# Expert weights fetched as one 2 MB transfer per chunk instead of two 1 MB halves

## The diff under test

The two halves of an expert chunk become one transfer of the whole slot. The weights are laid out in HBM so that a chunk is contiguous and gives each partition one run of 16 KB. SyncE waits until both halves of the chunk 8 before are used. The landing is counted on the first of the slot's two semaphores, and TensorE waits on that one for either half inside the expert loop. The transfers for the 19 chunks before the experts stay in halves. TensorE still counts `half_used` up after each half.

The waits of the opening round call `wait_half` with the round given too (0), so they take the new branch.

```diff
         def wait_half(eng, n, hf, it=None):
 
             landed = 16 * (n // RING + 1)
-            eng.wait_ge(half_in[n % RING][hf], landed if it is None else it * (16 * EPB * CPE // RING) + landed)
+            if it is None:
+                eng.wait_ge(half_in[n % RING][hf], landed)
+            else:
+                eng.wait_ge(half_in[n % RING][0], it * (16 * EPB * CPE // RING) + landed)
...
                 for e in range(EPB):
                     for j in range(CPE):
                         n = PRE + CPE * e + j
-                        for hf in range(2):
-
-                            sp.wait_ge(half_used, it * (2 * EPB * CPE) + (2 * (n - RING) + hf + 1))
-                            sp.dma_start(ring[:, n % RING, hf * HT:(hf + 1) * HT].rearrange("p k n -> p (k n)"),
-                                         w_experts[bass.ds((p * EPB + e) * (2 * CPE) + (2 * j + hf), 1)
-                                                   ].rearrange("a p n -> p (a n)")
-                                         ).then_inc(half_in[n % RING][hf], 16)
+                        sp.wait_ge(half_used, it * (2 * EPB * CPE) + (2 * (n - RING) + 2))
+                        sp.dma_start(ring[:, n % RING].rearrange("p k n -> p (k n)"),
+                                     w_experts[bass.ds((p * EPB + e) * CPE + j, 1)].rearrange("a p n -> p (a n)")
+                                     ).then_inc(half_in[n % RING][0], 16)
...
-    w_experts = np.empty((NE, CPE, 2, P, HT * CW), np.float32)
-    w_experts[:, 0:4] = blocks(np.asarray(w_gate_up)[0])
-    w_experts[:, 4:CPE] = blocks(np.asarray(w_down)[0])
+    w_experts = np.empty((NE, CPE, P, KT, CW), np.float32)
+    w_experts[:, 0:4] = np.asarray(w_gate_up)[0].reshape(NE, KT, P, 4, CW).transpose(0, 3, 2, 1, 4)
+    w_experts[:, 4:CPE] = np.asarray(w_down)[0].reshape(NE, KT, P, 2, CW).transpose(0, 3, 2, 1, 4)
```

More of the change, by code:

```diff
@@ L1205 @@
         "w_router": np.asarray(w_router)[0], "b_router": np.asarray(b_router)[0],
-        "w_experts": w_experts.reshape(NE * CPE * 2, P, HT * CW), "b_gate_up": np.asarray(b_gate_up)[0],
+        "w_experts": w_experts.reshape(NE * CPE, P, KT * CW), "b_gate_up": np.asarray(b_gate_up)[0],
         "b_down": np.asarray(b_down)[0], "g_final": np.asarray(g_final),
```

## What the kernel has to compute

```python
def moe_ffn(h, w_router, b_router, w_gate_up, b_gate_up, w_down, b_down):
    ...
    for e in range(N_EXPERTS):
        gu = t @ w_gate_up[e] + b_gate_up[e]          # 1024 -> 2048
        g = jnp.minimum(gu[:, :D_FF], SWIGLU_LIMIT)
        u = jnp.clip(gu[:, D_FF:], -SWIGLU_LIMIT, SWIGLU_LIMIT)
        y = ((u + 1) * (g * jax.nn.sigmoid(SWIGLU_ALPHA * g))) @ w_down[e] + b_down[e]
        out = out + combine[:, e:e + 1] * y
```

## Where the time went without the edit

| | before |
|---|---|
| time, median of 3 | 1130.78 us (1129.35 to 1133.99) |
| profiled execution, its own time | 1132.33 us |
| its span | 1130.6 us |
| PE busy | 1014.2 us (90%) |
| PE weight load busy | 656.4 us (58%) |
| DVE busy | 319.5 us (28%) |
| ACT busy | 142.4 us (13%) |
| moved over the span | 450.05 MB, mean 398 GB/s |
| expert transfers | 384, 1024 KB each, median 26.2 us from issue to landing |

### Its profile

The page is one execution under the profiler, slowest core; times in us unless marked ns, Lnnn a source line. Parts: engine busy times, 40 slices in busy tenths (PEclk is TensorE's granted clock), DMA queues, the critical chain, the costliest instruction groups (busy, mean ns, idle before and its releaser), DMA issues.

```text
span 1130.6 us, 19785 instructions
## 1 busy us (share of the span) xinstructions
PE 1014.2 (90%) x8006; PEld 656.4 (58%) x8006; DVE 319.5 (28%) x856; ACT 142.4 (13%) x285; POOL 12.5 (1%) x18
## 2 busy tenths in 40 slices
PE   5998989999999999999999898989898898989995
PEld 1767537656665656565656464656555565646562
DVE  1578844312121212121213121212122122212133
ACT  2103652000100010001000100010000000010002
POOL 0020000000000000000000000000000000000000
PEclk9899997999999999999999999999999999999998
DMA  9999962999999999999999999999999999999993
GB/s 375 404 416 411 420 195 109 421 421 384 414 421 421 420 422 422 422 422 422 422 422 422 421 422 422 422 421 422 422 423 422 422 422 422 422 422 422 422 421 142
DMA packets 66375, 450.05 MB, mean 398 GB/s; under 512 B 8566, under 2 KB 10920, under 8 KB 12488
## 3 DMA queue, kind: packets, MB, share of 16 engines
q1 hardware_dynamic: 65744, 447.57, 95.9%
q10 hardware_dynamic: 456, 1.52, 0.5%
q0 software_dynamic: 144, 0.52, 0.1%
HBM read 448.52 MB, written 1.07 MB: 398 GB/s over the span
## 4 chain that ended last, share of the span: by engine, by line
PE 48%; SPq 30%; DMA 12%; DVE 4%; issue 3%; ACT 2%; POOLq 0%; POOL 0%; ACTq 0%; DVEq 0%
SPq L309 29%; PE bank L1079 21%; PE bank L1144 10%; DMA ring<-w_experts 9%; PE bank L844 4%; PE bank L1046 4%; PE bank L1054 3%; DMA ring<-w_head 2%; PE bank L896 1%; DMA late<-b_gate_up 1%; PE bank L1132 1%; DVE ring L525 1%; ACT late L486 1%; PE bank L1075 1%; PE bank L967 1%
## 5 line engine op out<-in xcount | busy, mean ns | idle before, releaser
L1079 PE MATMUL bank<-ring,late 128*64 128x256 f32 x4096 | 470.3, 380 | 7.7 <-DMA ring<-w_experts 7.7
L1079 PEld LDWEIGHTS bank<-ring,late 128*64 128x64 f32 x4096 | 284.9, 137 | 153.5 <-DMA ring<-w_experts 12.9
L1144 PE MATMUL bank<-ring,late 128*64 128x256 f32 x2048 | 230.1, 381 | 23.5 <-ACT late L486 22.0
L1144 PEld LDWEIGHTS bank<-ring,late 128*64 128x64 f32 x2048 | 143.4, 137 | 103.2 <-ACT late L486 29.6
L755 DVE COPY late<-bank 64x512 f32<-64x512 f32 x32 | 21.9, 683 | 246.0 <-PE bank L1144 246.0
L743 DVE TENSOR_SCALAR late<-bank 128x256 f32<-128x256 f32 x64 | 27.2, 425 | 209.1 <-PE bank L1079 209.1
L736 DVE TENSOR_SCALAR late<-bank 128x512 f32<-128x512 f32 x32 | 22.1, 692 | 219.3 <-PE bank L1079 219.3
L1046 PEld LDWEIGHTS bank<-late,xn_rows 128*128 128x128 f32 x544 | 64.0, 197 | 7.2 <-issue 6.2
L1046 PE MATMUL bank<-late,xn_rows 128*128 128x128 f32 x544 | 67.2, 283 | 0.9 <-DVE late L700 0.9
L1054 PE MATMUL bank<-late 128*128 128x512 f32 x128 | 63.5, 641 | 3.2 <-issue 3.2
L480 ACT ACTIVATE late<-late 128x512 f32<-128x512 f32 x32 | 20.2, 632 | 307.9 <-DVE late L736 307.9
(11 more groups left out here) (158 smaller groups left out, 480.9 us busy)
## 6 DMA issues: line engine op xcount, KB each, us to landing
ring<-w_experts SPq DMA_DIRECT2D x384, 1024.0 KB, 26.2
ring<-w_head SPq DMA_DIRECT2D x36, 1024.0 KB, 19.5
late<-bias_lines SPq DMA_DIRECT2D x1, 2048.0 KB, 31.4
x_rows<-x SPq DMA_DIRECT2D x2, 512.0 KB, 4.6
gates<-b_ada_row SPq DMA_DIRECT2D x2, 512.0 KB, 18.1
ring<-w_kv SPq DMA_DIRECT2D x2, 512.0 KB, 17.4
out<-xn_rows SPq DMA_DIRECT2D x2, 512.0 KB, 2.6
late<-b_gate_up ACTq DMA_DIRECT2D x3, 256.0 KB, 8.7
```

The costliest lines, as they stand in the source:

```text
L1079: last = pe.matmul(to[half * SLOTS:(half + 1) * SLOTS, c * QW:(c + 1) * QW], xT_e[:, e // 2 % 2, k, odd * SLOTS:(odd + 1) * SLOTS], ring[: ...
L1144: last = pe.matmul(Y[rows * SLOTS:(rows + 1) * SLOTS, c * QW:(c + 1) * QW], actT[:, blk * P + part * SLOTS:blk * P + (part + 1) * SLOTS], ...
```

## Expected

The prediction took the DMA transfer rate to bound the kernel from about 190 us on, plus the two edges. It summed 1131 + 3.6 for the edges - 6 for half the fixed packet time = 1128 us, range 1119 to 1137.

## Timing with the edit

The edit saved 1.3% of the run time.

The changed kernel takes 1118.53 us in the median (1116.69 to 1119.33, 4 runs), the kernel before 1131.91 us (1129.35 to 1133.99, 4 runs). By these medians it is 13.4 us faster, about 1.2%. The measured ratio is 0.987, with an interval of 0.9855 to 0.9886, that is 13 to 16 us.

What follows compares the result with a forecast made beforehand.

Steps and rivals of the forecast that it cites:

- The transfers set the pace: From about 190 us on, DMA share 0.96 to 1.01 at 422 GB/s; PE has some 8% in hand.
- The fixed time was put at 7 ns a packet: In the DMA queues, sized from 20 to 80 us: 9 packets fewer save 65 ns of every 4.97 us.
- About half of the fixed time coming back: Expert stream, the likeliest case: 6 us less, giving 1128 us; within 0.5% had chance 0.54.
- the full return: Expert stream: all the fixed time of the packets saved comes back, 1.3% or 12 us of 920, giving 1122.4 us.
- Plus 3.6 us at the two edges: Stream restart and kernel end: PE finishes or waits for a whole chunk, not half, 1.8 us later at each.
- The way to slower: Just after the restart: late frees run the queue dry in three early expert pairs, 1140 us; slower had chance 0.10.

Runs made afterwards that it cites:

- The run with half the closing packets: The changed kernel with the earlier HBM layout, one 2 MB transfer per chunk in 8 KB runs and waits by chunk: 1133.2 us against 1133.24 us for the kernel before.

## Review

### Why the prediction was wrong

The kernel became 13.4 us faster, because each run of 16 KB travels as one packet and every large packet costs a DMA engine a fixed 9.4 ns that nothing hides. (Run in HBM and packet are one piece here, and no run tells whose price it is.) In the transfer-bound part an engine now handles 8 large packets per 2 MB chunk instead of 16, so a chunk takes 4.897 us and not 4.972 us. With the 8 KB runs put back alone (still one transfer of 2 MB, still waits by chunk) the kernel took 1133.2 us, against 1133.24 us for the kernel before beside it, so the whole gain hangs on the run length; with the runs cut to 4 KB in the kernel before it took 1158.68 us. Two terms of the prediction were sized wrong, both to the slow side: the share of the fixed time that comes back, and the two edges.

Point by point:

- **The transfers set the pace: right.** The DMA share is 1.01 before and after, and TensorE waits for data in both. The time followed the rate: 185 chunks of 75 ns are 13.9 us, against 13.4 us by the medians and 13 to 16 us by the interval.
- **The fixed time was put at 7 ns a packet, from a stretch of small packets near the start: right in kind, too small for the large ones.** The two steps of run length gave 9.4 and 9.3 ns. The prediction took 310 ns for each 8 KB packet of that stretch, which is its time at 422 GB/s and so holds its own fixed time already. With bytes at 435 GB/s, the rate that the three run lengths point to, the same stretch (60 us on 16 engines, 960 us of engine time) leaves 47 us for 5417 packets, an estimate of 8.7 ns each. The prediction also counted the small closing packet of each transfer as one that pays. It pays nothing that shows: with one closing packet fewer per 2 MB and 8 KB runs, 295.24 MB passed in 700 us, against 295.26 MB. So the saving is 8 times 9.4 = 75 ns per chunk, and not 9 times 7, some 65 ns. The Trainium skill, "DMA: Bandwidth & Descriptors", section "Why small descriptors are slow (HBM only)", states a fixed overhead of about 3 cycles for every packet. Its section "Where 436 GB/s comes from" has the fabric at 850 MHz; if the cycles are those of the fabric, that is an estimate of 3.5 ns. The runs agree that there is such a cost and put it at 9.4 ns, and the measurement decides. For transfers issued by GpSimd, the same page of the Trainium skill calls the bubble of a semaphore write about one cycle, in "Anatomy of one DMA — SWDGE (gpsimd) path". The run with half the closing packets, whose transfers SyncE issues, agrees.
- **"About half of the fixed time coming back": this step failed.** The prediction had 12 us for the full return and took 6, for fear that large packets overlap their fixed part with data. They don't: all of it came back, and it was 13.9 us. The engines were full before and after (share 1.01), and 9.4 ns from 16 KB to 8 KB runs and 9.3 ns from 8 KB to 4 KB leave no sign of an overlap. This term alone moves 1128 us to 1120 us.
- **Plus 3.6 us at the two edges: right as delays, too much in the time.** Both edges are there in the profiles. The restart, with one whole chunk to finish and not a half: data flow again 3 us after the first product of the experts starts before, and 4.6 us after it in the changed kernel. The end, with 32 products left and not 16: from the last landing to the end of the products it is 1.94 us before and 3.68 us after. But with the coarser waits alone, both halves on one count, the kernel took 1133.2 us, against 1133.28 us beside it (ratio 1.0005, 0.999 to 1.0021): 0.6 us, at most 2.4. In that run and in the kernel before alike the stream falls short again between 260 and 290 us (301 and 306 GB/s in 260 to 265 us), after TensorE has run products that free no slot from 246.8 to 257.9 us. That this second hole absorbs the delay at the restart was argued, not tried; the delay at the end it cannot absorb, but that one fits inside the 2.4 us. In the profile of the changed kernel the second hole is missing and both delays are there in full, so there they cost some 3.4 us and the missing hole gave back 2.0 us.
- **The way to slower, a queue that runs dry more often with late frees: did not happen.** In 200 to 300 us 40.86 MB passed before, 40.65 MB with the coarser waits alone, and 42.34 MB in the changed kernel.

With the measured terms the sum is 1131.9 - 13.9 + 0.6 = 1118.6 us, and 1118.53 us was measured. That it meets to 0.1 us is luck, since neither kernel's time is known that well and the clock plays in too. The four runs of the changed kernel had a mean granted clock of 0.983 to 0.986. Of 30 later runs of the kernel before, which had 0.978 to 0.985, the seven at 0.983 and above had a median of 1131.0 us, about 2 us less than all 30. At a like clock the change is thus worth some 12.5 us, which is the rate less one to two us of edges, and about 2 us more go with the higher clock. Whether the change keeps the clock up, or four runs met it by chance, is open.

### What to carry to other kernels

Where the DMA engines are full and move less than the most they could, count the packets of one engine: each large packet has a fixed price (9.4 ns here), so a layout in HBM that gives each partition a run twice as long halves that price per byte, and more bytes per transfer at the same run length buys nothing. Compare the delay by coarser waits with where the pacing engine is idle anyway. When an experiment adds waits to a long loop, look at the instruction queue before its time is read as the price of waiting.

### What the runs showed of the hardware

- A packet of 16 KB takes 4.897 us / 8 = 612 ns of an engine, two of 8 KB 621.5 ns, four of 4 KB 640 ns. Taking 9.4 ns off each leaves the same time per byte, at which 16 engines would move 435 GB/s (2.097 MB in 4.897 - 0.075 us, an estimate). The Trainium skill, "DMA: Bandwidth & Descriptors", section "Where 436 GB/s comes from", has 435.2 GB/s as the ceiling of the ports; the three run lengths agree, since they point to it.
- Transfers to 64 partitions halved the rate: with the same 16 KB runs, cut into partitions 0 to 63 and 64 to 127, the stream ran at 216 GB/s with a DMA share of 1.01, and the kernel took 2028.47 us. The Trainium skill, "SBUF — State Buffer", section "Door 1: The DMA port swizzle (why [64,N] ≈ [32,N])", states that partitions 0 to 63 cover only 8 of the 16 ports, and partitions 64 to 127 the other 8. The halved rate agrees.
- Two waits in place of one at each place of TensorE's expert loop cost 10.3 us (1143.56 against 1133.24 us), with 77 packets of instructions in place of 21, though the same coarse waits with no wait added cost nothing that could be measured (1133.2 against 1133.28 us).
- TensorE's granted clock drops to 0.50 (the lower level, 1.2 GHz) in 250 to 255 us of the profile before, and 8 products then take 6.30 us and not 3.70 us; in the profile after, in the same code, it stays at 1.00. The same comes in the last 8 products: 5.39 us before, 1.98 + 1.98 us after.
